# Sixteen first expert weight slots, router logits on halves, and the first weight split of each next stage ahead of the last outputs

## Chip, cores and metric

One core of a Trainium2 chip. The metric is the device time of one launch in microseconds (us), lower is better; the median of three runs of the kernel before is 1925.8 us.

## What is computed

A (256 tokens x 1024) float32 tensor goes through two blocks. The first has an adaptive-norm mixer (neighbourhood attention over latent and context tokens, a Fourier part, a short convolution, then an output projection) and a mixture of 32 experts: a router picks one of four groups of eight for each token and the two best experts in it, and `y += combine * ((silu(t @ w_gate[e]) * (t @ w_up[e])) @ w_down[e])`. The second block is a chain of six stages, each on an RMS-normed copy of x and added back:

```python
x = x + 0.5 * swiglu(rmsnorm(x, g), ffn_w_in, ffn_w_out)   # FFN, four times in all
x = x + dilated_window_attention(rmsnorm(x, g), ...)       # after the first FFN
x = x + latent_attention(rmsnorm(x, g), ...)               # after the third FFN
```

The order of the stages is FFN, dilated attention, FFN, FFN, latent attention, FFN. An FFN has 2816 hidden channels. All weights are float32 in HBM; the expert weights alone are 192 loads of 1 MB (1024 KB each), six for an expert.

## The kernel before, in words

Each engine has one instruction stream written out by hand, and semaphores tie them: SyncE (SP) issues nearly all DMAs, in program order, each behind the wait for its buffer; ScalarE (ACT), VectorE (DVE), GpSimd (POOL) and TensorE (PE) each run mixer, experts and then the six stages.

**Mixer to router.** At the mixer's end x is updated in four pieces; each of the two 128-token tiles is turned by eight PE transposes (`turn_x`), copied out of PSUM in two halves of four blocks (for tile 1 on DVE, line 2136) and multiplied with the router weights (`router(t)`, line 1669, eight k blocks). Line 2141 scales the logits, and a chain of small DVE operations picks the experts. PE's gather of line 1950 and the first expert product of line 1976 come after it.

**Experts.** `passes` runs 16 steps of two experts. A step needs 12 loads of 1 MB (m = 0 to 3 gate, 4 to 7 up, 8 to 11 down) in 12 slots over RAW, SPLIT and R. PE frees slots in pairs: four increments of `used` in `gate_up` (line 1976) and two in `down_product` (line 2037). `load` (line 1787) issues a load; `step_loads` waits for `used` of the step before, slot by slot, in order of m. Before the experts start, SP loads the 12 of step 0, and m = 0 and 1 of step 1 into two further places, `MORE`. From step 2 on, the loads for m wait until step 1 has used its m, wherever that stood.

**From the experts to the first FFN.** ACT squares both tiles of x and both of x times the final gain (XNF, line 2205) with running sums (line 2113, four instructions); POOL makes the two norms out of the sums (lines 2124 to 2130); DVE scales XNF into XN (line 119), then XNF into x (line 121).

**Stage entry** (`norm_and_transpose`). Per tile: ACT squares x with a sum (line 97), POOL makes rstd in two instructions (lines 109 and 111), DVE scales x into XN (line 125), PE transposes (line 137), ACT writes XH, the float32r high part, block by block (line 100), DVE writes XL, the rest (line 129), and PE's first products start block by block behind XL. Weights are split in the same way: ACT copies a chunk of RAW into HI, DVE subtracts into LO, and each product is three matmuls (HI x XH, HI x XL, LO x XH). The split of the next stage's first chunk stands at the entry: `first_high` on ACT behind the stage's last work and ahead of the squares, `first_low` on DVE in two parts, one between the additions to x and XN, one after XN. The chunk is 2048 columns for an FFN (lines 178 and 183), 1920 + 1152 for dilated (673, 679), 2016 + 672 for latent (743, 749).

**FFN.** Eleven iterations, each for two halves j of 128 hidden channels: `gate_up` (line 255, 48 matmuls), silu on ACT (203), product on DVE (228), its high and low parts (205, 230), `down` (line 265, 12 matmuls). `high_parts` (178, 198) and `low_parts` (189, 222) split gate/up and down weights; SP reloads each part of RAW (lines 169, 172) when its LO is written. PE ends an FFN with gate_up(1), down(0), down(1), and DVE adds the result to x (line 244). Before an FFN's first loads SP waits for all parts of both RAW buffers. On DVE, at an FFN's start, the order is low of down(0), low of gate/up(1), low of down(1), first product; ACT writes high of gate/up(1) after XH and after high of down(0).

Of the kernel before, what the change touches and what calls it, by code (L numbers as in the profile page):

```python
# [23 lines left out]
D = 1024  # L24
# [4 lines left out]
FF = 2816  # L29
# [33 lines left out]

def at_least(eng, sem, value):

    if not isinstance(value, int) or value > 0:
        eng.wait_ge(sem, value)
# [16 lines left out]
def norm_and_transpose(nc, M, n, g0, first_high, first_low):  # L84
# [28 lines left out]
    def dve():  # L113
        if n:
            first_low(0)
        if n == 0:
# [3 lines left out]
            for t in range(NT):  # L120
                v.tensor_scalar(X[:, t], M.XNF[:, t], M.RSB[:, t:t + 1], None, ALU.mult).then_inc(M.x_ready, 2)
        else:
# [3 lines left out]
            first_low(1)  # L126
# [17 lines left out]
def ffn(nc, M, n_norm, f, w_in, w_out, raw_free):  # L144
# [34 lines left out]

    def first_low(part):  # L180
        at = slice(D * part, D * part + D)
        v.wait_ge(s.gu_hi[0], u0 + 1)
        m = v.tensor_tensor(M.LO[:, 0, at], M.RAW[:, 0, at], M.HI[:, 0, at].bitcast(f32), ALU.subtract)
        if part:
            m.then_inc(s.gu_lo[0], 1)
# [6 lines left out]
    def act():  # L192
# [14 lines left out]
        high_parts(0, 0, first=True)  # L207
        high_parts(1, 0)
        silu(0, 0)
        with a.Fori(1, FF_TWICE) as i:  # L210
# [3 lines left out]
            silu(0, i)  # L214
        silu(1, FF_TWICE - 1)

    def dve():
# [14 lines left out]
        low_parts(0, 0, first=True)  # L232
        low_parts(1, 0)
        hidden(0, 0)
        with v.Fori(1, FF_TWICE) as i:
# [3 lines left out]
            hidden(0, i)  # L239
        hidden(1, FF_TWICE - 1)  # L240
# [47 lines left out]
def dilated(nc, M, n_norm, w_in, w_out, raw_free):  # L288
# [238 lines left out]
    def act():  # L527
# [37 lines left out]
        for f in range(3):  # L565
            turned_out(LAST, 1, f)
# [2016 lines left out]
```

## Time and profile before

| | |
|---|---|
| Median of three runs | 1925.8 us (1925.66 to 1926.97) |
| The profiled execution | 1925.49 us, span 1923.7 us, mean granted TensorE clock 0.981 |
| PE busy | 1821.4 us, 95% of the span |
| DVE, ACT, POOL busy | 917.8, 724.9, 108.6 us |
| Mean DMA rate | 229 GB/s; about 422 GB/s through most of the experts |

Stages by the profile: mixer to about 207 us, router to 218, experts to 691, the six stages from 699, 895, 1211, 1406, 1603 and 1726. An idle time is shown with what ended it; a row of a timeline gives start, duration, engine, line, operation, tiles and shapes, the count of merged instructions, and in brackets the idle time before it. A row of the chain of waits gives start, duration and what ran, with the number of instructions.

### The profile page before, as it was taken

Reading aid. Unit: us, or ns where it says so; the run is one execution under the profiler, and the core shown is the slowest. Engines: PE = TensorE matmul, PEld = TensorE weight load, DVE = VectorE, ACT = ScalarE, POOL = GpSimd, SP = SyncE. Lnnn points to the kernel's source line nnn. Section 1 sums busy time; section 2 is a strip of 40 time slices with the busy share of each in tenths; the row PEclk is TensorE's granted clock in tenths of the full one; section 3 lists DMA queues with packets and bytes.
Section 4 is the critical chain, followed back from the end, with each engine's and each line's share of the span. In section 5 each row is a group of like instructions: output and inputs, shape, how many; then the busy total and the mean of one; then the engine's idle time right before and its main releaser. Section 6 shows DMA issues by size and latency. Waiting matters only on the chain.

```text
span 1923.7 us, 29661 instructions
## 1 busy us (share of the span) xinstructions
PE 1821.4 (95%) x11474; PEld 1418.9 (74%) x11474; DVE 917.8 (48%) x1290; ACT 724.9 (38%) x1159; POOL 108.6 (6%) x113
## 2 busy tenths in 40 slices
PE   5989899999999979999999999999999998899998
PEld 3966544434444359998899996899989997759998
DVE  4863312212122155455877773554554554635454
ACT  2343222212112144444555552444444443634433
POOL 1010000000000000001212211000000001200000
PEclk8999899999999989999999999999999999999999
DMA  9875599999999965665754542466466555026653
GB/s 377 299 247 202 203 414 421 421 422 422 422 422 422 422 190 175 196 178 165 220 151 114 149 110 66 145 183 195 132 197 195 177 180 209 2 74 188 195 177 108
DMA packets 317319, 441.89 MB, mean 230 GB/s; under 512 B 11845, under 2 KB 270405, under 8 KB 289349
## 3 DMA queue, kind: packets, MB, share of 16 engines
q1 hardware_dynamic: 314424, 431.59, 64.5%
q0 software_dynamic: 2560, 8.40, 1.3%
q10 hardware_dynamic: 272, 1.05, 0.2%
q8 instruction: 40, 0.66, 0.1%
q14 instruction: 23, 0.19, 0.0%
HBM read 439.95 MB, written 1.05 MB: 229 GB/s over the span
## 4 chain that ended last, share of the span: by engine, by line
PE 77%; DMA 13%; DVE 4%; ACT 2%; POOL 1%; issue 1%; SPq 0%; DVEq 0%; POOLq 0%; ACTq 0%
PE PS L255 26%; PE PS L265 12%; DMA R<-w_up 11%; PE PS L349 10%; PE PS L1976 7%; PE PS L1583 4%; PE PS L2037 3%; PE PS L1950 2%; PE PS L636 1%; PE PS L1719 1%; PE PS L1042 1%; PE PS L421 1%; DMA R<-w_down 1%; PE PS L495 1%; PE PS L478 1%
## 5 line engine op out<-in xcount | busy, mean ns | idle before, releaser
L255 PE MATMUL PS<-XH,HI 128*128 128x256 f32 x1408 | 400.3, 284 | 2.3 <-DVE XL L129 1.2
L255 PE MATMUL PS<-XL,HI 128*128 128x256 f32 x1408 | 399.5, 284 | 0.0
L255 PE MATMUL PS<-XH,LO 128*128 128x256 f32 x1408 | 399.4, 284 | 0.0
L255 PEld LDWEIGHTS PS<-XH,HI 128*128 128x128 f32 x1408 | 271.1, 193 | 7.2 <-issue 2.5
L255 PEld LDWEIGHTS PS<-XL,HI 128*128 128x128 f32 x1408 | 271.2, 193 | 3.1
L255 PEld LDWEIGHTS PS<-XH,LO 128*128 128x128 f32 x1408 | 271.1, 193 | 0.0
L189 DVE TENSOR_TENSOR LO<-RAW,HI 128x2048 fp32r<-128x2048 f32 x84 | 192.6, 2293 | 117.4 <-ACT HI L178 117.4
L198 ACT ACTIVATE HI<-RAW 128x1024 fp32r<-128x1024 f32 x88 | 93.6, 1064 | 289.5 <-PE PS L265 289.5
L222 DVE TENSOR_TENSOR LO<-RAW,HI 128x1024 fp32r<-128x1024 f32 x88 | 107.8, 1225 | 190.9 <-ACT HI L198 190.9
L1976 PE MATMUL PS<-SPLIT,ARENA 128*64 128x512 f32 x512 | 170.0, 594 | 11.8 <-DMA R<-w_up 11.8
L178 ACT ACTIVATE HI<-RAW 128x2048 fp32r<-128x2048 f32 x88 | 167.8, 1906 | 3.5 <-issue 2.1
L265 PE MATMUL PS<-HI,HH 128*128 128x512 f32 x352 | 138.0, 392 | 0.0
L265 PE MATMUL PS<-LO,HH 128*128 128x512 f32 x352 | 138.0, 392 | 0.0
L265 PE MATMUL PS<-HI,HL 128*128 128x512 f32 x352 | 136.9, 389 | 0.0
L349 PE MATMUL PS<-HI,XL 128*128 128x384 f32 x384 | 134.4, 350 | 2.4 <-DVE LO L336 2.2
L349 PE MATMUL PS<-HI,XH 128*128 128x384 f32 x384 | 129.0, 336 | 0.0
L349 PE MATMUL PS<-LO,XH 128*128 128x384 f32 x384 | 128.9, 336 | 0.0
L1976 PEld LDWEIGHTS PS<-SPLIT,ARENA 128*64 128x64 f32 x512 | 53.7, 137 | 85.6 <-issue 58.8
L1881 DVE TENSOR_TENSOR ARENA<-ARENA,PS 128x512 f32<-128x512 f32 x16 | 17.4, 1086 | 195.0 <-ACT ARENA L1829 195.0
L1976 PE MATMUL PS<-RAW,ARENA 128*64 128x512 f32 x368 | 109.1, 592 | 0.0
L2037 PE MATMUL PS<-R,ARENA 128*64 128x512 f32 x480 | 106.3, 595 | 0.1
L1976 PEld LDWEIGHTS PS<-RAW,ARENA 128*64 128x64 f32 x368 | 34.7, 137 | 70.3 <-issue 70.2
(350 smaller groups left out, 2951.7 us busy)
## 6 DMA issues: line engine op xcount, KB each, us to landing
RAW<-ffn_w_in SPq DMA_DIRECT2D x176, 512.0 KB, 5.0
R<-w_down SPq DMA_DIRECT2D x64, 1024.0 KB, 16.6
SPLIT<-w_up SPq DMA_DIRECT2D x48, 1024.0 KB, 22.6
RAW<-w_gate SPq DMA_DIRECT2D x46, 1024.0 KB, 19.5
RAW<-ffn_w_out SPq DMA_DIRECT2D x88, 512.0 KB, 3.6
RAW<-a_w_in SPq DMA_DIRECT2D x69, 512.0 KB, 5.2
R<-w_ada SPq DMA_DIRECT2D x24, 1024.0 KB, 11.2
SPLIT<-w_gate SPq DMA_DIRECT2D x16, 1024.0 KB, 23.1
```

Source lines behind the costliest of these rows:

```text
L178: a.activation(M.HI[:, j, 0:2048], M.RAW[:, j, 0:2048], ACT.Copy).then_inc(s.gu_hi[j], 1)
L189: v.tensor_tensor(M.LO[:, j, 0:2048], M.RAW[:, j, 0:2048], M.HI[:, j, 0:2048].bitcast(f32), ALU.subtract).then_inc(s.gu_lo[j], 1)
L198: a.activation(dn(M.HI, j), dn(M.RAW, j), ACT.Copy).then_inc(s.dn_hi[j], 1)
L222: v.tensor_tensor(dn(M.LO, j), dn(M.RAW, j), dn(M.HI, j).bitcast(f32), ALU.subtract).then_inc(s.dn_lo[j], 1)
L255: m = e.matmul(GU[j][:, T * q:T * q + T], gu(w, j)[:, q, k, :], x[:, k, :], start=(k == 0 and n == 0), stop=(k == KT - 1 and n == 2))
L265: m = e.matmul(Y[:, 2 * t + q], h[:, j, 128 * t:128 * t + 128], dn(w, j)[:, 512 * q:512 * q + 512], start=first and n == 0, stop=last and ...
L349: m = e.matmul(FB[t][:, 0:AW], x[:, k, 128 * t:128 * t + 128], part(w, slot)[:, k].rearrange("p g n -> p (g n)"), start=(k == 0 and n == 0 ...
L421: return e.matmul(SCORES[h][t][:, g * w:(g + 1) * w], QT[64 * h:64 * h + 64, j, g, 128 * t:128 * t + 128], KTT[64 * h:64 * h + 64, j, g, 0 ...
L1583: mm = e.matmul(FB[n % 2][:, 256 * m:256 * m + 256], l, r, start=(k == 0 and q == 0), stop=(k == KT - 1 and q == 2))
L1950: m = e.matmul(PS[:, 4 + k // 4, 128 * (k % 4):128 * (k % 4) + 128], XN[:, t, 128 * k:128 * k + 128], M.OH[:, par, t], start=t == 0, stop= ...
L1976: mm = e.matmul((GB, UB)[m // 4][CAP * x:CAP * x + CAP], M.XG[:, k, CAP * x:CAP * x + CAP], w[x][:, 512 * kk:512 * kk + 512], start=k == 0 ...
L2037: mm = e.matmul(PS[CAP * x:CAP * x + CAP, 2 + q, :], M.HT[:, 128 * f + CAP * x:128 * f + CAP * x + CAP], w[x][:, at:at + 512], start=f == ...
```

## The change

- **Experts.** `MORE` has four places: the two new ones lie over SPARE (XL and its neighbours) and over the end of R and the head of MASK. m = 2 of step 1 is loaded ahead of m = 7 of step 0, m = 3 ahead of m = 8, behind waits for the last gate rows (`gb_done`, `rows_in`). `step_loads` for step 1 starts at m = 4.
- **Router.** `router(1)` waits for each half of the copied tile on its own.
- **Experts to first FFN.** The fourth square with its sum is a tensor_tensor_reduce on DVE. DVE's subtraction for the first chunk comes after XN, in one instruction, in place of x's scaling; x is scaled in the FFN's own DVE stream, behind the low part of gate/up(1), and ACT waits for that ahead of its first silu.
- **Stage entries.** `first_high` and `first_low` of the next stage stand ahead of the last silu (ACT) and the last hidden product (DVE) of an FFN, ahead of the last output copy and the additions to x in the attentions. Dilated and latent chunks go in two parts: the late one (`high`, `low`) stays at the entry, ahead of the squares on ACT and behind XN on DVE. For an FFN, high of gate/up(1) is written between the squares and XH, and low of gate/up(1) comes first behind XL.
- **FFN loads.** Each part of RAW is waited for on its own.

The latent functions change as the dilated ones shown. The diff, cut:

```diff
     def act():
-        if n:
-            first_high()
+        late.high()
         for t in range(NT if n else 0):
             a.wait_ge(M.x_ready, 4 * n + 2 * t + 2)
             at_least(a, M.squared, NT * (n - 1) + t)
             a.activation(M.JUNK[:], X[:, t], ACT.Square, scale=D ** -0.5, accum_out=SS[:, t:t + 1]).then_inc(M.squared, 1)
+        late.second_high()
         for k in range(KT):
             a.wait_ge(M.turned, 4 * n + k // 2 + 1)
             a.activation(XH[:, k], TRB[k // 2][:, T * (k % 2):T * (k % 2) + T], ACT.Copy,
...
     def dve():
-        if n:
-            first_low(0)
         if n == 0:
             v.wait_ge(M.mix.rs, 10)
             for t in range(NT):
                 v.tensor_scalar(XN[:, t], M.XNF[:, t], M.RSB[:, 2 + t:3 + t], None, ALU.mult).then_inc(M.xn_done, 1)
-            for t in range(NT):
-                v.tensor_scalar(X[:, t], M.XNF[:, t], M.RSB[:, t:t + 1], None, ALU.mult).then_inc(M.x_ready, 2)
+            late.first_low()
         else:
             for t in range(NT):
                 v.wait_ge(M.rstd, 4 * (n - 1) + 2 * t + 2)
                 v.tensor_scalar(XN[:, t], X[:, t], RS[:, t:t + 1], None, ALU.mult).then_inc(M.xn_done, 1)
-            first_low(1)
+            late.low()
         for k in range(KT):
             v.wait_ge(M.xh_done, KT * n + 2 * (k // 2) + 2)
             v.scalar_tensor_tensor(XL[:, k], TRB[k // 2][:, T * (k % 2):T * (k % 2) + T],
...
 
     def sync():
+        def load(j, i, gu_free, dn_free):
+            gu_free(i)
+            for q in range(2):
+                sp.dma_start(gu(M.RAW, j)[:, q], w_in_v[:, :, bass.ds(i * 256 + (j * 128 + q * FF), 128)]
+                             ).then_inc(s.gu_in[j], 16)
+            dn_free(i)
+            sp.dma_start(dn(M.RAW, j), w_out_v[bass.ds(i * 2 + j, 1)].rearrange("a p n -> p (a n)")
+                         ).then_inc(s.dn_in[j], 16)
+
         for j in range(2):
-            for wait in raw_free:
-                wait(sp, j)
-        with sp.Fori(0, FF_TWICE) as i:
+            load(j, 0, lambda i: raw_free[0](sp, j), lambda i: raw_free[-1](sp, j))
+        with sp.Fori(1, FF_TWICE) as i:
             for j in range(2):
-                sp.wait_ge(s.gu_lo[j], i + (u0 + 1))
-                for q in range(2):
-                    sp.dma_start(gu(M.RAW, j)[:, q], w_in_v[:, :, bass.ds(i * 256 + (j * 128 + q * FF), 128)]
-                                 ).then_inc(s.gu_in[j], 16)
-                sp.wait_ge(s.dn_lo[j], i + (u0 + 1))
-                sp.dma_start(dn(M.RAW, j), w_out_v[bass.ds(i * 2 + j, 1)].rearrange("a p n -> p (a n)")
-                             ).then_inc(s.dn_in[j], 16)
+                load(j, i, lambda i: sp.wait_ge(s.gu_lo[j], i + (u0 + 1)), lambda i: sp.wait_ge(s.dn_lo[j], i + (u0 + 1)))
...
-        high_parts(0, 0, first=True)
-        high_parts(1, 0)
+        for j in range(2):
+            high_parts(j, 0, first=True)
+        if f == 0:
+            a.wait_ge(M.x_ready, 4)
         silu(0, 0)
         with a.Fori(1, FF_TWICE) as i:
             high_parts(0, i)
             silu(1, i - 1)
             high_parts(1, i)
             silu(0, i)
+        M.after(n_norm).first_high()
...
-        low_parts(0, 0, first=True)
-        low_parts(1, 0)
+        gu_low(1, 0)
+        for t in range(NT if f == 0 else 0):
+            v.tensor_scalar(X[:, t], M.XNF[:, t], M.RSB[:, t:t + 1], None, ALU.mult).then_inc(M.x_ready, 2)
+        for j in range(2):
+            low_parts(j, 0, first=True)
         hidden(0, 0)
         with v.Fori(1, FF_TWICE) as i:
             low_parts(0, i)
             hidden(1, i - 1)
             low_parts(1, i)
             hidden(0, i)
+        M.after(n_norm).first_low()
         hidden(1, FF_TWICE - 1)
...
@@ -564,6 +572,7 @@
             exponent(LAST, 1, t)
         for f in range(3):
             turned_out(LAST, 1, f)
+        M.after(n_norm).first_high()
         output(LAST, 1)
...
@@ -602,6 +611,7 @@
         for t in range(NT):
             shifted(LAST, 1, t)
             divided(LAST, 1, t)
+        M.after(n_norm).first_low()
         add_output(nc, M, s, v)
...
+    def first_high(late):
+        (lo, hi), used, sem = ((EARLY, M.ffn.gu_used, s.w_in[0]), (LATE, M.ffn.dn_used, M.late_in))[late]
+        a.wait_ge(used[0], FF_TWICE + 1)
+        a.wait_ge(sem, 48)
+        a.activation(part(M.HI, 0)[:, lo:hi], part(M.RAW, 0)[:, lo:hi], ACT.Copy).then_inc(s.w_hi[0] if late else M.mix.xh, 1)
+
+    def first_low(late):
+        lo, hi = (EARLY, LATE)[late]
+        v.wait_ge(*((s.w_hi[0], 1) if late else (M.mix.xh, 2 * KT + 4)))
         m = v.tensor_tensor(part(M.LO, 0)[:, lo:hi], part(M.RAW, 0)[:, lo:hi], part(M.HI, 0)[:, lo:hi].bitcast(f32), ALU.subtract)
-        if half:
+        if late:
             m.then_inc(s.w_lo[0], 1)
...
 
         def router(t):
             for k in range(KT):
+                if t and k % 4 == 0:
+                    e.wait_ge(s.tm, 2 * KT + 2 + k // 4)
                 mm = e.matmul(PS[:, 2 + t, 0:NL], M.XT2[:, k, 128 * t:128 * t + 128], M.WRS[:, k, :],
                               start=k == 0, stop=k == KT - 1)
...
         turn_x(1, (0, 1))
-        e.wait_ge(s.tm, 2 * KT + 3)
         router(1)
...
-    MORE = [M.XT2.rearrange("p k t -> p (k t)"), M.SLOT14]
+    MORE = [M.XT2.rearrange("p k t -> p (k t)"), M.SLOT14, M.SPARE[:, 512:512 + SR], M.R_MASK[:, 5 * SR:6 * SR]]
+    MORE_IN = [M.mix.w_first[0], M.mix.w_first[1], M.mix.x_in, M.mix.c_in]
...
@@ -1801,13 +1815,17 @@
                     if m == 3:
                         sp.wait_ge(M.mix.fb_full, N_USES)
                     if m == 7:
+                        load(1, 2, MORE[2], MORE_IN[2])
                         sp.wait_ge(M.att.pt_full, 16)
                     if m == 8:
+                        sp.wait_ge(M.mix.gb_done, 4)
+                        sp.wait_ge(M.moe.rows_in, 16 * 12)
+                        load(1, 3, MORE[3], MORE_IN[3])
                         sp.wait_ge(M.mix.y_done, 4)
                     load(0, m)
                 M.router_read(sp)
-                for m in range(len(MORE)):
-                    load(1, m, MORE[m], M.mix.w_first[m])
+                for m in range(2):
+                    load(1, m, MORE[m], MORE_IN[m])
                 step_loads(0, 1, 0, done=len(MORE))
...
-        M.first_high()
+        M.after(-1).first_high()
         for n, (x, sums) in enumerate(((M.X, M.SS), (M.XNF, M.SSB))):
-            for t in range(NT):
+            for t in range(NT - n):
                 a.wait_ge(s.fin, 1 + n * (1 + t))
                 a.wait_ge(M.mix.sq, 4 + NT + 2 * n + t)
...
-        p.wait_ge(M.mix.sq, 4 + 3 * NT)
+        p.wait_ge(M.mix.sq, 4 + 3 * NT - 1)
+        p.wait_ge(s.fin, 4)
...
         v.wait_ge(M.mix.cx_in, 32)
         for t in range(NT):
             v.tensor_tensor(M.XNF[:, t], M.X[:, t], M.NFR, ALU.mult).then_inc(s.fin, 1)
-        for part in range(2):
-            M.first_low(part)
+        v.wait_ge(s.fin, 3)
+        v.tensor_tensor_reduce(out=M.YS, in0=M.XNF[:, 1], in1=M.XNF[:, 1], scale=1 / D, scalar=0.0, op0=ALU.mult, op1=ALU.add,
+                               accum_out=M.SSB[:, 1:2]).then_inc(s.fin, 1)
```

## Rows read from the trace of the kernel before

**Rows 1.** Page, parts 4 and 2: the chain that ended last; GB/s in 40 slices

```profile
PE 77%; DMA 13%; DVE 4%; ACT 2%; POOL 1%; issue 1%; SPq 0%; DVEq 0%; POOLq 0%; ACTq 0%
...
GB/s 377 299 247 202 203 414 421 421 422 422 422 422 422 422 190 175 196 178 165 220 151 114 149 110 66 145 183 195 132 197 195 177 180 209 2 74 188 195 177 108
```

**Rows 2.** Timeline of SP: DMA issues of expert weights around the first steps

```profile
230.80 0.33 SPq L1787 DMA_DIRECT2D RAW<-w_gate  x1
...
234.23 3.76 SPq L1787 DMA_DIRECT2D SPLIT<-w_up  x3
...
246.21 4.33 SPq L1787 DMA_DIRECT2D R<-w_down  x4
```

**Rows 3.** Busy time by stretch: us, PE, PEld, DVE, ACT, POOL, PEclk, DMA, GB/s

```profile
245.00:250.00 5.00, 5.00 (x26) 1.72 (x24) 0.35 (x1) 0.00 (x0) 0.00 (x0) 1.00 0.93 344
```

**Rows 4.** Timeline of DVE and PE: second token tile's router logits

```profile
207.43 1.29 DVE L2136 COPY ARENA<-PS 128x512 f32<-128x512 f32 x2 [0.76 <-PE PS L1663]
...
208.78 1.98 PE L1669 MATMUL PS<-ARENA 128*128 128x36 f32 x16 [0.94 <-DVE ARENA L2136]
```

**Rows 5.** Timelines of DVE, ACT, POOL: from the experts to the first FFN

```profile
694.49 2.35 DVE L183 TENSOR_TENSOR LO<-RAW,HI 128x1024 fp32r<-128x1024 f32 x2
...
695.88 1.06 ACT L2113 ACTIVATE ARENA<-ARENA 128x1024 f32<-128x1024 f32 x1
...
695.84 1.05 POOL L2125 TENSOR_SCALAR RSB<-SS 128x2 f32<-128x2 f32 x1
...
697.45 1.01 POOL L2130 TENSOR_TENSOR RSB<-RSB,HF 128x4 f32<-128x4 f32 x1
```

**Rows 6.** Timeline of DVE: a tensor_tensor_reduce, in the dilated stage

```profile
937.97 0.96 DVE L448 CUSTOM_DVE_ANT_0 ARENA<-PS,MASK 128x768 f32<-128x768 f32 x1 [1.21 <-PE PS L421]
```

**Rows 7.** Timeline of PE: start of the first FFN's second gate-and-up product

```profile
709.90 0.39 PE L255 MATMUL PS<-XH,HI 128*128 128x256 f32 x1 [0.51 <-DVE LO L189]
```

**Rows 8.** Timelines of POOL and DVE: first norm tile where the dilated attention starts

```profile
892.03 2.20 POOL L109 TENSOR_SCALAR RS<-SS 128x1 f32<-128x1 f32 x1 [193.57 <-ACT ARENA L97]
...
892.04 2.15 DVE L679 TENSOR_TENSOR LO<-RAW,HI 128x1920 fp32r<-128x1920 f32 x1
```

**Rows 9.** Timelines of POOL and DVE: the same where the second FFN starts

```profile
1209.22 0.19 POOL L109 TENSOR_SCALAR RS<-SS 128x1 f32<-128x1 f32 x1 [42.34 <-ACT ARENA L97]
...
1209.49 0.55 POOL L111 TENSOR_TENSOR RS<-RS,HF 128x1 f32<-128x1 f32 x1
...
1210.71 0.75 DVE L125 TENSOR_SCALAR ARENA<-X,RS 128x1024 f32<-128x1024 f32 x1
```

**Rows 10.** Timeline of POOL: starts of third FFN, latent attention, fourth FFN

```profile
1404.23 1.27 POOL L109 TENSOR_SCALAR RS<-SS 128x1 f32<-128x1 f32 x1 [192.08 <-ACT ARENA L97]
...
1599.67 2.31 POOL L109 TENSOR_SCALAR RS<-SS 128x1 f32<-128x1 f32 x1 [192.09 <-ACT ARENA L97]
...
1725.26 0.58 POOL L109 TENSOR_SCALAR RS<-SS 128x1 f32<-128x1 f32 x1 [0.89 <-ACT ARENA L97]
```

**Rows 11.** Chain of waits and timeline of ACT: the end of the second FFN

```profile
1398.12 3.44 PE PS L265 x15
...
1398.16 0.38 ACT L203 ACTIVATE ARENA<-PS 128x256 f32<-128x256 f32 x1 [2.59 <-PE PS L255]
...
1400.81 1.92 ACT L178 ACTIVATE HI<-RAW 128x2048 fp32r<-128x2048 f32 x1 [1.36 <-DMA RAW<-ffn_w_in]
```

**Rows 12.** Page, part 5: the low part of 2048 FFN weight columns

```profile
L189 DVE TENSOR_TENSOR LO<-RAW,HI 128x2048 fp32r<-128x2048 f32 x84 | 192.6, 2293 | 117.4 <-ACT HI L178 117.4
```

**Rows 13.** Chain of waits: first gate-and-up products of third and fourth FFN, and a later one

```profile
1410.90 12.67 PE PS L255 x96
...
1426.32 5.75 PE PS L255 x48
...
1729.55 13.53 PE PS L255 x96
```

**Rows 14.** Busy time by stretch (columns as in rows 3): inside the fourth FFN's first product

```profile
1730.00:1732.00 2.00, 2.00 (x11) 2.00 (x11) 2.00 (x6) 2.00 (x5) 0.00 (x0) 0.50 1.07 312
```

More of the change, by code:

```diff
@@ L61, with __init__ @@
     pass
+class Parts:
+    def __init__(self, first_high, first_low, high=None, low=None, second_high=None):
+        nothing = lambda: None
+        self.first_high, self.first_low = first_high, first_low
+        self.high, self.low, self.second_high = high or nothing, low or nothing, second_high or nothing
 def at_least(eng, sem, value):
@@ L667, in pe @@
             out(n, range(KT - 1, KT)).then_inc(s.y_done, 1)
-    def first_high():
-        for (lo, hi), used, sem in ((EARLY, M.ffn.gu_used, s.w_in[0]), (LATE, M.ffn.dn_used, M.late_in)):
-            a.wait_ge(used[0], FF_TWICE + 1)
-            a.wait_ge(sem, 48)
-            m = a.activation(part(M.HI, 0)[:, lo:hi], part(M.RAW, 0)[:, lo:hi], ACT.Copy)
-        m.then_inc(s.w_hi[0], 1)
-    def first_low(half):
-        lo, hi = (EARLY, LATE)[half]
-        v.wait_ge(s.w_hi[0], 1)
+    def first_high(late):
[6 more added lines that the diff above has]
+        v.wait_ge(*((s.w_hi[0], 1) if late else (M.mix.xh, 2 * KT + 4)))
         m = v.tensor_tensor(part(M.LO, 0)[:, lo:hi], part(M.RAW, 0)[:, lo:hi], part(M.HI, 0)[:, lo:hi].bitcast(f32), ALU.subtract)
-        if half:
+        if late:
             m.then_inc(s.w_lo[0], 1)
-    return sync, act, pool, dve, pe, first_high, first_low
+    return sync, act, pool, dve, pe, Parts(*(lambda late=late, f=f: f(late) for late in range(2) for f in (first_high, first_low)))
 def add_output(nc, M, s, v):
@@ L968, in act @@
                 turn_out(n + 1)
+            if n == PAIRS:
+                M.after(n_norm).first_high()
             if n:
@@ L1006, in dve @@
             divided(n, 1)
+        M.after(n_norm).first_low()
         for n in range(4):
@@ L1084, in pe @@
             out(n, range(7, 8)).then_inc(s.y_done, 1)
-    return sync, act, pool, dve, pe, first_high, first_low
+    return sync, act, pool, dve, pe, Parts(*(lambda late=late, f=f: f(late) for late in range(2) for f in (first_high, first_low)))
 def rope_tables(nc, M):
@@ L2257, in program @@
         M.HI, M.LO = sb("HI", [128, 2, SLOT], f32r), sb("LO", [128, 2, SLOT], f32r)
+        with nc.sbuf_tensor("R_MASK", [128, 11776 + N_MASK], f32) as M.R_MASK:
+            pass
         M.R = sb("R", [128, 11776])
@@ L2434, in program @@
         M.XN, M.OT, M.JUNK = xn, ot, junk
-        phases = []
+        phases, all_parts = [], []
+        M.after = lambda n: all_parts[n + 1] if n + 1 < len(all_parts) else Parts(nothing, nothing)
         n_ffn = 0
@@ L2439, in program @@
             if kind == "ffn":
-                sync, act, dve, pe, high, low = ffn(nc, M, n, n_ffn, A["ffn_w_in"][n_ffn // 2, n_ffn % 2], A["ffn_w_out"][n_ffn // 2, n_ffn % 2],
+                sync, act, dve, pe, parts = ffn(nc, M, n, n_ffn, A["ffn_w_in"][n_ffn // 2, n_ffn % 2], A["ffn_w_out"][n_ffn // 2, n_ffn % 2],
                                          before)
@@ L2445, in program @@
             elif kind == "dilated":
-                sync, act, pool, dve, pe, high, low = dilated(nc, M, n, A["a_w_in"], A["a_w_out"], before)
+                sync, act, pool, dve, pe, parts = dilated(nc, M, n, A["a_w_in"], A["a_w_out"], before)
                 before = [after_dilated]
             else:
-                sync, act, pool, dve, pe, high, low = latent(nc, M, n, A["b_w_in"], A["b_w_q_up"], A["b_w_kv_up"], A["b_w_out"], before)
+                sync, act, pool, dve, pe, parts = latent(nc, M, n, A["b_w_in"], A["b_w_q_up"], A["b_w_kv_up"], A["b_w_out"], before)
                 before = [after_latent]
-            if n == 0:
-                M.first_high, M.first_low = high, low
-            n_act, n_pool, n_dve, n_pe = norm_and_transpose(nc, M, n, KT * n, high, low)
+            all_parts.append(parts)
+            n_act, n_pool, n_dve, n_pe = norm_and_transpose(nc, M, n, KT * n, parts)
             phases.append((sync, n_act, act, n_pool, pool, n_dve, dve, n_pe, pe))
```

32 lines of the change are left out of this document (13 added, 19 removed).

## The prediction

> **What bounds the kernel now.** The first view is the chain that ended last, with the DMA rate beneath it [rows 1]: PE carries 77% of the end and DMA 13%, and that 13% is the second half of the experts, where the rate stands at 422 GB/s, slice after slice. So only two kinds of change can pay: an earlier start of the steady stream of expert loads, and shorter stretches in which PE has nothing. The second kind stands at the stage entries, where POOL, ACT and DVE make the norm while PE rests. The next views are therefore SP's timeline at the start of the experts [rows 2] and the timelines of POOL, DVE and ACT at each entry [rows 5, 8 to 10]. The reader is to see there one thing above all: POOL's first instruction of a norm, one column wide, takes 0.19 us at one entry [rows 9] and 2.20, 1.27 and 2.31 us at three others [rows 8, 10]. At those three a DVE subtraction of the next weight chunk starts with it, and it ends with the subtraction [rows 8].
>
> **Sixteen slots: 0.** A load is 1.049 MB, at 422 GB/s 2.49 us, so two loads out of the stream promise 5.0 us. But look at the issues [rows 2]. Before, SP has m = 2 at 230.80, m = 4 at 234.23, and the four w_down loads at 246.21, each when PE has freed its slot. Six loads fill 14.9 us, about 232 to 247, and the stream then runs dry for a moment: 344 GB/s in 245 to 250, a share of 0.93 [rows 3]. From 246.21 on it never stops. With the change four loads start at 234.23 and are done by about 245.5; the w_down loads still come at 246.21, since PE frees their slots no sooner, and everything behind them is as before. The early loads buy idle time of the DMA engines, not time of the stream. They cost nothing either: they go out while PE is bound by its own work in the mixer, and each delays at most the load behind it by 2.5 us, long before PE asks for that one. The new waits in SP's stream (last gates, gate rows) stand ahead of one that ends later, the last output's.
>
> **Router on halves: 0.65.** The copy of the second tile is two instructions in 1.29 us, and PE's 16 passes, 1.98 us, start behind both [rows 4]. Now the first eight start behind the first: half of 1.29, 0.65 us, sooner, and the last eight are not late (0.99 against 0.65). Picks, gather, every `used` and with them the w_down issue and the stream all shift by 0.65.
>
> **Experts to first FFN: 1.05 + 0.5.** POOL's pow (697.45 to 698.46) waits for the fourth square, 695.88 to 697.0 with its sum, and for the instruction of line 2125, held until 696.89 beside DVE's two subtractions [rows 5]. The square goes to DVE at 694.6. A tensor_tensor_reduce of 768 columns took 0.96 us [rows 6]; at its pace 1024 take 1.3 with the sum: 695.9. Line 2125 then needs 0.19, as a free one does [rows 9], the addition behind it as much, and pow 1.01: 697.4 with the gaps for 698.46, 1.05 us. The bounds: 1.2 if POOL's two first instructions run beside the new one, 0 if it takes as long as square and hold together.
> Here the Trainium skill speaks against the move: "SBUF — State Buffer", section "Who interferes with whom", says that a DVE instruction with two SBUF inputs and a GpSimd one that reads SBUF exclude each other for a whole instruction. By it the new DVE instruction holds line 2125 as the subtraction did and the sum keeps 1.05; without it the term would be 1.2. The rows of 2.20 beside 2.15 agree with it.
> Behind XN, the FFN's second product waits 0.51 us for its low part [rows 7]. High moves ahead of XH, low to the front behind XL, so that wait goes: 0.5. What DVE does before is moved, not removed: x's scaling (two at 0.75, as the like in rows 9) and two low parts (1024 columns, 1.2 each by rows 5) now stand in front of the first hidden product. They are done some 4 us after PE has begun gate_up(1), which takes 5.75 [rows 13], so that product covers them; ACT's new wait for x ends sooner still, and behind it hangs only the silu.
>
> **Dilated entry: 2.0.** Line 109 falls from 2.20 to 0.19 [rows 8, 9]: 2.0 on the path, and the second tile follows 1.5 behind the first as before. **Latent entry: 2.1**, 2.31 to 0.19; **third FFN: 1.1**, 1.27 to 0.19 [rows 10]. **Second FFN: 1.1.** Its line 109 is free already, but XN starts at 1210.71 behind a subtraction while pow was done at 1210.04 [rows 9]: 0.6; and its gap before the second product is the one of rows 7 again: 0.5. **Fourth FFN: 0.4**, the second tile's 0.58 to 0.19 [rows 10]: its transposes, not the first tile's, end the wait there.
>
> **What the moved split costs.** In three FFN ends it stands before the last silu and product. Take the second FFN: ACT is free for 2.59 us before its last silu at 1398.16, and the high part takes 1.92 [rows 11]: no delay. DVE's low part takes 2.29 [rows 12] and ends at 1399.8 (1395.57 + 1.92 + 2.29), while the product would have started at 1398.6. Product, high and low part, each about 0.4 by the silu's 0.38, follow in 1.3: 1401.1. PE has down(0), 12 of the matmuls that chain counts at 0.23, from 1398.12 to 1400.87 [rows 11], and then waits: 0.25. For latent (2016 columns) 0.15, for dilated (1920) 0.0. So -0.4; between 0 and -2.5 (nothing hidden). In the attentions both engines rest there while PE works through the output product. Loads: each FFN's first ones are asked for part by part, so sooner than before; nothing else stands in SP's queue then.
>
> **The clock: 1.2.** The granted clock halves when PE rests, and stays at 0.50 for a while after PE is back: in the fourth FFN's first product it is 0.50 in 1730 to 1732, PE fully busy [rows 14]. The same 96 matmuls took 12.67 and 13.53 us at two entries [rows 13] and 96 at the later pace of 5.75 for 48 would take 11.5 [rows 13]: so up to 2.0 lies in it, per entry. PE's rest shrinks by 2 us at dilated and latent, by 1 or less elsewhere. Where the low stretch ends is not mine to place; over six entries 0 to 5 can come back, or 1 be lost if stretches fall worse. I take a fifth of the six entries' 6: 1.2.
>
> **The sum.** 0.65 + 1.55 + 2.0 + 1.1 + 1.1 + 2.1 + 0.4 - 0.4 = 8.5, with the clock 9.7. The profiled execution took 1925.5 us; so 1915.8 us. The median of three is 1925.8, the same but for 0.3.
>
> **Rivals.**
> 1. *The slots do pay*, in full 5.0 on top: 1910.8. For: 2 MB less in a stream bound by DMA. Against: the dip of rows 3, and one issue time that PE sets. 6%.
> 2. *POOL is not freed by the move*, because its long first instruction has another cause than DVE (a cold start after 190 us without work): then 2.0 + 2.1 + 1.1 stay, 5.2: 1921. Against: rows 9, also after a long rest, 0.19. 4%.
> 3. *Given back.* The attentions' first weight chunks or the last DVE chains end at their old times, a load or DVE's next chain being late next: half of 4.1 goes, with part of the clock: 1919. For: PE waits for LO once more in the dilated stage. Against: that LO hangs on the same start. 8%.
> 4. *Slower: the copy in front of the last silu waits for its load.* ACT is in order; behind it hang silu, product, down(1) and the stage's end. Its slack is 2.59 - 1.92 = 0.67 us; from there each us that the load is late is one of PE's, at three ends. If the third FFN's load landed when it does now, 1400.8 [rows 11], copy, low part and product would put PE at 1406.3 for 1400.9, 5.4 us. Three times it is 16.2, less 8.5: 1933. It decides from 2.8 us beyond the slack each (8.5 in all). Against: only the third FFN's copy waits for a DMA at all before, and that load's waits are the ones now split. 2%.
>
> **Numbers.** Forecast 80%, 1915.8 us. About 0.2%, 3.9 us, is what a measurement of this kernel tells from no change. Faster by more (under 1921.9) hold the forecast, rivals 1 and 3 and half of 2: 0.95. Within: the rest of 2, and mishaps of the clock: 0.03. Slower: 0.02. The range: the sum's low ends (reduce 0.5 less, hidden products 2 more, clock -1) give 1920; its high end with 5 of the clock 1912. With rival 1 and 3 partly inside, 1911.8 to 1919.8.
>
> **What the profile after would show.** Right: line 109 at about 0.2 us at the first tile of all five entries; no 0.5 us before the first and second FFN's second product; the w_down issue still about 15.4 us behind the one at 230.80's place (now missing), that is 0.65 earlier than 246.21, with a longer pause in the DMA before it; the gather 0.65 earlier; PE's down(1) up to 0.3 late at the second FFN's end. Wrong: last expert load landing more than 2 us earlier than the shift of the gather; line 109 still over 1 us; ACT waiting for a DMA ahead of a last silu. The stages' starts tell each term apart.

## The result, and the profile after

The changed kernel took 1919.7 us in the median of seven runs (1918.5 to 1921.1) where the kernel before took 1927.0 in the same session (seven runs, 1925.7 to 1928.3): ratio 0.9963, 95% interval 0.9953 to 0.9973. That is 7.2 us, faster by more than the 0.2% that the prediction named, and 2.5 us less than its 9.7. The profiled execution of the changed kernel took 1919.7 us too, that of the kernel before 1925.5, less than any of its seven runs; so the two traces, with spans of 1917.9 and 1923.7 us, are only 5.8 us apart.

The page first, parts 4 and 2, against [rows 1]:

```profile
PE 77%; DMA 13%; DVE 4%; ACT 2%; issue 2%; POOL 1%; SPq 0%; DVEq 0%; POOLq 0%; ACTq 0%
...
GB/s 378 300 248 225 187 405 421 422 422 422 422 422 422 422 203 179 196 182 163 220 147 117 144 151 48 130 184 193 178 155 188 178 188 210 2 88 176 196 177 107
```

Nothing has changed hands: the stream of expert loads still sets the second half of the experts at 422 GB/s, PE the rest. So the difference has to be read at the places that the prediction named, one by one.

**POOL is freed.** Timeline of POOL at the dilated entry, against [rows 8]:

```profile
888.99 0.19 POOL L118 TENSOR_SCALAR RS<-SS 128x1 f32<-128x1 f32 x1 [193.02 <-ACT ARENA L105]
```

2.20 us has become 0.19, after the same long rest of 193 us, with no DVE subtraction beside it. PE's first product of the stage starts 2.29 us earlier against the end of the stage before it.

**But the product that it frees runs slowly.** Busy time by stretch (columns as in rows 3) of the kernel after, in the dilated entry, behind that stage's wait for its second low parts, and in the third FFN's entry:

```profile
893.00:901.00 8.00, 7.74 (x34) 7.37 (x33) 5.93 (x10) 5.94 (x10) 0.00 (x0) 0.67 0.74 197
914.00:920.00 6.00, 4.81 (x19) 4.81 (x20) 5.83 (x7) 2.21 (x1) 2.73 (x2) 0.72 0.66 175
...
1404.00:1412.00 8.00, 7.72 (x41) 7.35 (x42) 6.39 (x10) 4.92 (x10) 0.00 (x0) 0.61 0.00 0
```

The first and the third of these stretches in the kernel before:

```profile
893.00:901.00 8.00, 5.03 (x21) 4.66 (x22) 5.94 (x10) 3.16 (x10) 3.08 (x4) 0.57 0.18 50
...
1404.00:1412.00 8.00, 4.77 (x21) 4.40 (x22) 5.82 (x10) 3.89 (x12) 3.11 (x4) 0.62 0.45 136
```

They had mean clocks of 0.57 and 0.62, nearly the same, but PE was busy in 5.03 and 4.77 us of them; now it is busy in 7.74 and 7.72. The low stretch (0.50, that is 1.2 of 2.4 GHz) is still there, and what has moved under it is work instead of rest. The second line is a low stretch that the kernel before did not have (1.00 in 914 to 920). The chain of waits shows the price, against [rows 13]:

```profile
915.19 6.00 PE PS L357 x24
...
1406.24 13.51 PE PS L263 x96
```

Those 24 took 4.44 us before. The third FFN's 96 start 4.66 us earlier than before and end 3.82 earlier: the 0.84 between stayed with the clock. The same happened at the gather (the 32 products with which PE picks the tokens of the first expert), which starts 0.95 us earlier and ends 0.05 earlier:

```profile
217.57 6.12 PE PS L1968 x32
```

Before, this was 5.22 us.

So the gain comes and goes from stage to stage. PE's first product of the six stages starts 2.50, 5.31, 3.04, 4.66, 5.29 and 5.79 us earlier than before: the dilated stage takes 318.07 us from its first product to the next stage's (894.34 to 1212.41) where it took 315.80 (899.65 to 1215.45), and gives back 2.3 us.

**The gaps before the second products are gone**, where the clock lets it be seen. Chain, second FFN:

```profile
1212.41 11.90 PE PS L263 x96
```

There is no wait inside, where [rows 7] had 0.51 us.

**The split at an FFN's end costs more than forecast.** Timeline of PE at the end of the second FFN, against [rows 11]:

```profile
1396.67 0.39 PE L273 MATMUL PS<-HI,HL 128*128 128x512 f32 x1
1397.27 0.47 PE L273 MATMUL PS<-HI,HH 128*128 128x512 f32 x1 [0.21 <-DVE HL L234]
```

The wait is the forecast one and shows 0.21 us. But the 24 products around it (down(0) and down(1)) take 6.11 us from first start to last end, against 5.63 in one piece: behind a wait the next product no longer overlaps the last one's end, and its first is longer (0.47 for 0.39). So a wait shown as 0.21 costs 0.48.

**The slots did something.** Busy time by stretch at the place of [rows 3]:

```profile
245.00:250.00 5.00, 5.00 (x26) 1.72 (x24) 0.40 (x1) 0.00 (x0) 0.00 (x0) 1.00 0.74 261
...
246.00:247.00 1.00, 1.00 (x8) 0.39 (x6) 0.00 (x0) 0.00 (x0) 0.00 (x0) 1.00 0.12 49
```

the second of these stretches in the kernel before:

```profile
246.00:247.00 1.00, 1.00 (x8) 0.42 (x6) 0.00 (x0) 0.00 (x0) 0.00 (x0) 1.00 1.00 418
```

and the DMA issues of the four w_down loads, KB each and median us from issue to landing, of the kernel after, and then of the kernel before:

```profile
R<-w_down SPq DMA_DIRECT2D x4, 1024.0 KB, 6.7
```

```profile
R<-w_down SPq DMA_DIRECT2D x4, 1024.0 KB, 8.4
```

SP issues them at 246.16 where it was 246.21 [rows 2]: 0.05 us earlier, and not 0.65 with the router, since the gather gave that back to the clock. But before, they took 8.4 us to land, because a backlog stood in front of them: in 246 to 247 the DMA engines ran at a share of 1.00 and 418 GB/s. Now that stretch is nearly empty, 0.12 and 49 GB/s. The stream is ahead by the backlog, not by nothing.

### The profile page after: what moved, and what is told of

Read it like the earlier page. It is cut to its first block, busy times and chain, and to the rows that moved or that the text cites. A ratio compares the mean times of both kernels' runs of the same rounds, so it can differ in the third digit from the quotient of the medians.

```text
span 1917.9 us, 29592 instructions
## 1 busy us (share of the span) xinstructions
PE 1827.1 (95%) x11474; PEld 1422.1 (74%) x11474; DVE 918.9 (48%) x1288; ACT 723.3 (38%) x1157; POOL 100.3 (5%) x113
## 3 DMA queue, kind: packets, MB, share of 16 engines
q10 hardware_dynamic: 272, 1.05, 0.2%
HBM read 439.95 MB, written 1.05 MB: 230 GB/s over the span
## 4 chain that ended last, share of the span: by engine, by line
PE 77%; DMA 13%; DVE 4%; ACT 2%; issue 2%; POOL 1%; SPq 0%; DVEq 0%; POOLq 0%; ACTq 0%
PE PS L263 26%; PE PS L273 12%; DMA R<-w_up 11%; PE PS L357 10%; PE PS L1994 7%; PE PS L1595 4%; PE PS L2055 3%; PE PS L1968 2%; PE PS L646 1%; PE PS L1733 1%; PE PS L1054 1%; PE PS L429 1%; DMA R<-w_down 1%; PE PS L503 1%; PE PS L486 1%
## 5 line engine op out<-in xcount | busy, mean ns | idle before, releaser
L190 DVE TENSOR_TENSOR LO<-RAW,HI 128x2048 fp32r<-128x2048 f32 x88 | 201.6, 2291 | 137.9 <-ACT HI L186 137.9
L1994 PE MATMUL PS<-SPLIT,ARENA 128*64 128x512 f32 x504 | 166.4, 594 | 10.7 <-DMA R<-w_up 10.6
## 6 DMA issues: line engine op xcount, KB each, us to landing
R<-w_ada SPq DMA_DIRECT2D x24, 1024.0 KB, 11.1
```

What stands on the lines that cost most here:

```text
L190: v.tensor_tensor(M.LO[:, j, 0:2048], M.RAW[:, j, 0:2048], M.HI[:, j, 0:2048].bitcast(f32), ALU.subtract).then_inc(s.gu_lo[j], 1)
L1994: mm = e.matmul((GB, UB)[m // 4][CAP * x:CAP * x + CAP], M.XG[:, k, CAP * x:CAP * x + CAP], w[x][:, 512 * kk:512 * kk + 512], start=k == 0 ...
```

## The experiments

All times are medians. The first four ran beside the kernel before at 1927.4 us, the second four at 1927.9, the last four at 1930.3, so numbers are compared inside a group, and over groups by the ratio to the kernel before (the change itself: 0.9963).

**1. Without the two new slots** (the router halves and the rest stay):

```diff
-    MORE = [..., M.SLOT14, M.SPARE[:, 512:512 + SR], M.R_MASK[:, 5 * SR:6 * SR]]
+    MORE = [..., M.SLOT14]
```

> The changed kernel without its two new expert slots (the spare rows and the mask's columns), so that only two chunks of step 1's expert weights have a slot of their own; the rest of the change stays. The forecast had the slots at 0: 1919.7 us again, and the expert stream's last chunk lands as before. The reading of the two traces has them at 1.5: some 1921.2, with the expert phase's last chunk landing 1.5 us later. The rival with the slots in full: 1924.7. If the step 1 chunks decide nothing, all three lines of expert waits keep their times.

1919.8 us, ratio 0.9956 [0.9942, 0.9970]: not distinguishable from the change, so the rival with 5 us is out. Between 0 and 1.5 the runs can't tell, but the traces can: see below, behind experiment 12.

**2. The split back at the entries:**

```diff
     def act():
+        if n:
+            late.first_high()
         late.high()
 ...
-        M.after(n_norm).first_high()
         silu(1, FF_TWICE - 1)
```

(and the same for the low parts on DVE, and in both attentions)

> The changed kernel with the split of the next stage's first chunk put back behind the previous stage's end, at all five entries from the dilated stage on; the order of the parts inside the entries and the rest of the change stay. By the forecast's terms (dilated 2.0, latent 2.1, third feed-forward 1.1, second 0.6, fourth 0.4, less 0.4 for what the split costs where it now stands) it is 5.8 slower: 1925.5. By the traces the starts of the products moved by 6.5, of which some 3 to 4 were lost again to TensorE's clock: if that loss belongs to the change and not to this one execution, it is 2.5 to 3.5 slower, 1922.2 to 1923.2. If the split at the ends costs as much as it frees, 1919.7.

1926.6 us, ratio 0.9993 [0.9981, 1.0005], 0.0030 or 5.8 us above the change. That is the forecast 5.8, but partly by luck. It is not the order of before: here a whole low part of 2048 columns stands ahead of the normed rows, where before half of it did. At a steady clock that alone is 2.7 us at the second, third and fourth FFN (experiment 7), so this run prices the moves too high, and the clock blurs it.

**3. PE kept busy in the pauses.** Its products' results are unused:

```diff
+        for _ in range(8 if n else 0):
+            e.matmul(M.PS[:, 5, 0:128], M.ID[:], M.ID[:], start=True, stop=True)
         for t in range(NT):
             e.wait_ge(M.xn_done, NT * n + t + 1)
```

> The changed kernel with eight products of the identity with itself (results unused) in front of each of the five entries' transposes, in the 2.0 to 2.3 us in which TensorE waits for the first normed rows. If the low clock that follows a pause takes back part of the entries' gain, the granted clock stays at 1.00 across the entries and the time falls by 2 to 5 us: 1915 to 1918. If the clock falls for another reason, nothing changes or the eight products are in the way: 1919.7 to 1922, with the clock at 0.50 in the same stretches.

1914.4 us, ratio 0.9929 [0.9910, 0.9947], 6.5 us below the change by the ratios, and a little below the expected 1915 to 1918. The chain of this kernel, where the third FFN's first product starts:

```profile
1402.70 11.90 PE PS L265 x96
```

11.90 us against 13.51. Its busy time by stretch there:

```profile
1404.00:1412.00 8.00, 8.00 (x68) 8.00 (x67) 6.52 (x9) 4.38 (x6) 0.00 (x0) 1.00 0.23 65
```

68 products where the changed kernel had 41 in the same stretch (the entry begins 3.5 us earlier here), at a clock of 1.00 for 0.61, and the clock is 1.00 across all five entries. Two low stretches came anew, inside the latent stage (1615 to 1619 and 1636 to 1643). Work that computes nothing made the kernel faster, so the low clock behind the pauses is a cost on the path, not a by-product.

**4. A second use of the extra slots:** step 2's first four chunks ahead of step 1's later ones.

```diff
+                for m in range(len(MORE)):
+                    sp.wait_ge(s.used, m + 1)
+                    load(2, m)
                 step_loads(0, 1, 0, done=len(MORE))
+                step_loads(1, 0, 0, done=len(MORE))
+                step_loads(1, 1, 0)
```

> The changed kernel with one more use of the four extra slots: step 2's first four chunks are loaded into their own slots as soon as step 0 has used these, ahead of step 1's remaining chunks, so that the queue does not stand idle from 222 to 236 us. If the expert stream is what sets the pace until the last expert, as the trace suggests (4 chunks of 1 MB at 420 GB/s are 10 us, in the 14 us that the queue idles), the time falls by 8 to 10 us: 1910 to 1912. If TensorE sets the pace of the experts after all, as the forecast's mean share of 0.93 was read, it stays at 1919.7.

1915.6 us, ratio 0.9937 [0.9918, 0.9956]: faster, but my 8 to 10 us were wrong. The busy time by stretch tells why:

```profile
260.00:264.00 4.00, 4.00 (x22) 1.22 (x18) 0.00 (x0) 0.00 (x0) 0.00 (x0) 1.00 0.55 164
272.00:276.00 4.00, 4.00 (x20) 1.29 (x18) 0.93 (x3) 0.00 (x0) 0.00 (x0) 1.00 0.15 61
```

The queue's idle time moved from before 236 us to 260 and 272: the later loads go round twelve slots, which PE frees. A slot that serves once more gives its lead once, and only as far as the ring has room for the loads behind.

**5 and 6. Both kernels with fillers in all pauses over 0.9 us**, so that the change can be priced at a steady clock (a helper places n such products of the identity before a wait):

```diff
+def hold(M, e, n):
+    for _ in range(n):
+        e.matmul(M.PS[:, 5, 384:512], M.ID[:], M.ID[:], start=True, stop=True)
```

> The kernel before, with products of the identity with itself (results unused) in TensorE's pauses of over 0.9 us: 19 and 3 around the ranks of the experts, 32, 16, 9, 13, 17 and 10 in front of the six stages' transposes, 8 in the dilated stage's wait for its second low parts, 8, 6 and 3 in the latent stage. It keeps the clock up, so that it can be compared with the changed kernel with the same fillers, both without the clock's share. Its own time: 4 to 9 us below the kernel before if the low stretches behind the pauses cost it (1918 to 1923); 1927 if not.

> The changed kernel with the same fillers, fewer where its pauses are shorter (28, then 8 in front of the other five stages). Against the kernel before with fillers the clock is out of the difference. The forecast's sum without its clock term: 8.5 us faster. Summed over the two traces from stage to stage, without the stretches at 0.50: 9.2 us faster. If the change gained less in itself and the clock had no part in the miss: 6 to 7 us. Own time: 1909 to 1914 by the first two.

1924.2 and 1913.2 us: 10.9 apart, more than either sum. The fillers save the kernel before only 3.7 us, where 4 to 9 were expected.

**7. The split at the entries, with fillers:**

```diff
-        hold(M, e, [28, 8, 8, 8, 8, 8][n])
+        hold(M, e, [28, 16, 14, 17, 17, 14][n])
```

and the edit of experiment 2.

> The changed kernel with fillers, and with the split of each next stage's first chunk back behind the previous stage's end (16, 14, 17, 17 and 14 fillers there, as the pauses are longer). Against the changed kernel with fillers it shows what moving the five splits gains at a steady clock: by the forecast's terms 5.8 us (2.0, 2.1, 1.1, 0.6, 0.4, less 0.4 for the split where it now stands), by the traces 6.2. The rest up to the kernel before with fillers is then the router, the slots, the experts' end and the second product: 2.2 to 3.1. If most of the 6.8 us seen without fillers was the clock, it is under 4.

1921.4 us, 8.2 above experiment 6, where 5.8 or 6.2 was expected. So the moves gain at a steady clock too; the clock had hidden some of it. But not all of the 8.2 is theirs, because the whole low part ahead of the normed rows holds POOL and DVE longer than the half of the kernel before. POOL at the third FFN's entry of this kernel, where [rows 10] has 1.27:

```profile
1400.19 2.34 POOL L125 TENSOR_SCALAR RS<-SS 128x1 f32<-128x1 f32 x1 [190.83 <-ACT ARENA L112]
```

From DVE's last addition to x to PE's first product, this kernel takes 0.80, 1.07 and 0.79 us more than the kernel before with fillers (experiment 10) at the second, third and fourth FFN: 2.7 in all. That leaves 5.5 for the moves, and 5.4 rather than 2.8 for the rest up to experiment 5.

**8. The reload, with fillers** (the edit of experiment 4 on experiment 6):

```diff
+                    load(2, m)
```

> The changed kernel with fillers, and with step 2's first four chunks loaded ahead of step 1's later ones. The trace of this reload without fillers shows the queue idle at 260 to 264 and 272 to 278 us instead, and by 300 us only 0.3 MB more moved, so at a steady clock it is worth 0.3/0.42 = 0.7 us, 0.4 to 1.3. If the 4 us that it gained without fillers were the stream's, it is 4 us below the changed kernel with fillers.

1912.7 us, 0.5 below experiment 6, inside the spread of either. Most of the 4 us of experiment 4 was therefore not the stream's. Of the stream it can be 1.5 us (experiment 11). The two traces without fillers, experiment 4 and the changed kernel, are 2.7 us apart, and PE's busy time times one minus the granted clock, summed from 205 us on, is 1.4 us less in experiment 4 (17.9 for 19.3). So the stream's 1.5 and the clock's 1.4 account for the difference.

**9 and 10. Fewer fillers where they were late.** In experiments 5 and 6 they ran at the low clock into the work that they preceded.

```diff
-        hold(M, e, [28, 8, 8, 8, 8, 8][n])
+        hold(M, e, [10, 8, 8, 8, 8, 8][n])
```

and in the kernel before 12 for 32, and 12 for 19 ahead of the ranks.

> The changed kernel with fillers, but 10 instead of 28 in front of the first feed-forward stage: there the 28 began only after 3.57 us of TensorE's own issue time, ran at the low clock and ended 1.9 us after the normed rows were ready (16 transposes until 700.63 us where the experts' last product ended at 686.81, a distance of 13.8 us against 11.3 without fillers). Expected 2 to 3 us below the 1913.2 of the kernel with 28: 1910 to 1911.5. If the clock there matters more than the late end, it is slower: 1914.

> The kernel before with fillers, 12 instead of 32 in front of the first feed-forward stage and 12 instead of 19 ahead of the ranks of the experts, where its fillers had run 1.5 us into the gather. Against the changed kernel with 10 there it is the change at a steady clock, with less of the fillers' own delay than the first pair (1924.2 against 1913.2, 10.9 us). Forecast's sum 8.5; summed from the traces of the first pair, entry by entry, 11.0 to 12.0 (among it 0.8 in each of the third and fourth feed-forward's entries for the gap ahead of their second products, which the forecast had only in the first two). So 1920 to 1923.

1909.2 (1908.5 to 1910.1) and 1920.3 us (1917.3 to 1921.1): 11.1 apart. The second is as expected, the first 0.8 us below its range. The starts of PE's first product of each stage, from the two timelines, give the change term by term:

| first product of | before, with fillers | after, with fillers | earlier by |
|---|---|---|---|
| last expert's down product | 677.80 | 675.15 | 2.65 |
| first FFN | 701.43 | 697.47 | 3.96 |
| dilated attention | 897.34 | 890.83 | 6.51 |
| second FFN | 1212.18 | 1205.31 | 6.87 |
| third FFN | 1407.13 | 1398.90 | 8.23 |
| latent attention | 1603.13 | 1592.41 | 10.72 |
| fourth FFN | 1725.16 | 1714.10 | 11.06 |

Of the 2.65, 2.07 are there when the experts begin. Only 0.6 of that is the router's; the rest is the mixer, which ended earlier, and a low stretch at 211 to 215 us that experiment 10 had and 9 had not, so this pair flatters the change by about 1 us (2.65 where router and slots give 1.75). In the next row another 0.3 is the fillers': the 16 transposes behind them took 2.27 us in experiment 10 and 1.93 in 9. Behind the last row there is one more term, inside the fourth FFN. The chain of experiment 10, and then of experiment 9:

```profile
1729.46 2.30 DVE LO L195
...
1731.81 6.02 PE PS L261 x48
```

```profile
1714.10 11.90 PE PS L269 x96
```

At a steady clock the low part holds the second product of the third and fourth FFN too: 1725.16 to 1737.83 is 12.67 us, against 11.90, so 0.77 each. In the kernel before, the low clock stretched the first 48 products there and hid the wait [rows 13].

**11. Without the two new slots, with fewer fillers** (the edit of experiment 1 on experiment 9):

```diff
-    MORE = [..., M.SLOT14, M.SPARE[:, 512:512 + SR], M.R_MASK[:, 5 * SR:6 * SR]]
+    MORE = [..., M.SLOT14]
```

> The changed kernel with fewer fillers and without its two new expert slots. Forecast's 0: the same time as with them. By the queue's bytes (after 300 us the changed kernel has moved 0.15 MB more than the kernel before): 0.15/0.42 = 0.4 us slower. By the two profiled executions' last chunks: 1.5 us slower. The rival in full: 5 us slower.

1911.5 us (1910.5 to 1912.9), 2.3 slower than experiment 9. Not all of it is the slots: its expert products begin at 222.69 us and those of experiment 9 at 221.03, since its low stretch fell on the gather, so up to 1.7 us is the clock's. For the slots I took how far the stream stands behind the first expert product, in every kernel with a profile: the landing of one late w_up load less that product's start. In the chain of the kernel after it is the load that lands at 522.86 + 25.50 = 548.36:

```profile
522.86 25.50 DMA R<-w_up
```

That is less 223.62, the start of the first expert product. The five kernels with two extra slots have 325.23 to 326.67 us, mean 325.81; the seven with four have 324.56 to 324.74, mean 324.66; the two with the reload 323.2 and 323.0. So the two slots are worth 1.15 us (with a spread of 1.4 us among the kernels without them), and the reload 1.5 more.

**12. The early low part in two pieces**, around the last hidden product:

```diff
-        M.after(n_norm).first_low()
+        M.after(n_norm).low_half(0)
         hidden(1, FF_TWICE - 1)
+        M.after(n_norm).low_half(1)
```

> The changed kernel with fewer fillers, and with the early low part of the next stage's first chunk at each feed-forward stage's end in two pieces, one ahead of the last hidden product and one behind it, in VectorE's wait for the first sum. The low part ahead of the last hidden product delayed the last down products by 0.26 to 0.49 us at the first three of these ends (by the traces with fillers 0.34, 0.49 and 0.43). If that is the split's price there, this is 0.9 to 1.3 us faster than the same kernel with one piece. The forecast had 0.4 for it. If the second piece makes the sums late, nothing or up to 1 us slower.

1908.6 us (1906.9 to 1909.6), ratio to the kernel before 0.9891 [0.9873, 0.9910]: the fastest of all, though 0.6 below experiment 9 is inside the spread. In the traces the dilated stage, third FFN and latent attention start nearer to the stage before by 0.24, 0.47 and 0.40 us, 1.1 in all, as expected. It is the version to keep: fillers and halves, with the change.

## Why the prediction was wrong in its size

The sign, the place and most of the mechanism held, but the time was 3.9 us above the forecast (1919.7 for 1915.8), almost at the upper edge of the range. Two errors of opposite sign make it up: the structure gave more than 8.5, and the clock took where it should have given. That the time still fell inside the range is luck in part.

- **The clock: forecast +1.2, measured about -3 to -5. This is the step that failed.** With fillers the change gives 11.1 us (experiments 9 and 10, about 1 of it by favour of that pair) or 10.9 (5 and 6), in the plain kernels 7.2: some 3 to 4 us by the medians went to the clock. The profiles of the plain kernels say the same: PE's busy time times one minus the granted clock, summed by stretches of 1 us from the router (205 us) on, is 15.5 us before and 19.3 after. The 3.9 more lie around the gather (0.9), in the dilated stage (2.5) and in the third FFN's entry (0.5). Ahead of 205 us, in the mixer's own work, it is 8.6 before and 6.6 after, with no gain to show for it but 0.4 us. The forecast reasoned that less rest means less low clock. The traces show that pauses of 1.95 to 2.3 us remain at every entry and that the low stretch follows them as before; a shorter pause only puts products where rest was. Bounds of "0 to 5 back, or 1 lost" left the real case out. How much of the 3.9 belongs to the change, and how much to where the stretches happened to fall, stays open: experiments 4 and 8 (some 4 us and 0.5 us for the same edit) suggest that the placement alone moves some us.
- **Slots: forecast 0, measured 1.15.** The rows' mean share of 0.93 in 245 to 250 was read as a stream run dry at 246.21. It was still full from 246 to 247, and the loads issued at 246.21 stood behind a backlog, 8.4 us to land for 6.7. The 5 us of rival 1 are excluded: PE's pace, not the number of loads, sets when the later ones go out.
- **Router on halves: forecast 0.65.** In the plain kernels the gather starts 0.95 earlier, some 0.4 of which is the mixer's, which ended earlier in this execution, so 0.6; then 0.90 of it went to the clock inside the gather (6.12 for 5.22). Right in itself, worth nothing on the path there.
- **Experts to first FFN: forecast 1.05, measured 0.96 in the plain traces** (3.27 less 1.54 at the stream's end and 0.77 of the gap), and 1.3 with fewer fillers, of which 0.3 is theirs. The new square on DVE took 1.22 us, for 1.3, and POOL's instruction of line 2142 beside it 1.25, as the forecast had it with line 2125 held. Timeline of DVE and of POOL, kernel after, against [rows 5, 6]:

```profile
693.05 1.22 DVE L2226 CUSTOM_DVE_ANT_0 ARENA<-ARENA 128x1024 f32<-128x1024 f32 x1
```

```profile
693.07 1.25 POOL L2142 TENSOR_SCALAR RSB<-SS 128x2 f32<-128x2 f32 x1 [484.66 <-ACT ARENA L2131]
694.41 0.19 POOL L2143 TENSOR_SCALAR RSB<-SS 128x2 f32<-128x2 f32 x1
```

  Two POOL instructions of the same form, one behind the other: 1.25 us beside DVE's reduce, 0.19 once it has ended. That agrees with the Trainium skill, "SBUF — State Buffer", section "Who interferes with whom", by which a DVE instruction with two SBUF inputs shuts out a GpSimd one that reads SBUF for its whole length. With the 0.19 us at the dilated entry it settles rival 2.
- **Gap before the second product: forecast 0.5 at two FFNs, measured 0.77 at all four.** Twice the wait was read (0.51) and not its cost: the 96 products with a wait take 12.67, without 11.90. At the other two the forecast saw none, since it read them only as 96 at a low clock. This alone is 2.1 us of structure that the sum lacked.
- **Dilated 2.0, latent 2.1, third FFN 1.1, second 0.6, fourth 0.4:** from the table, taking out gaps and splits, 2.0, 2.15, 1.1, 0.4, 0.3. Right, but for 0.2 at the second.
- **The moved split: forecast -0.4 (0.0, 0.25, 0.15), measured -1.2** (0.25, 0.49, 0.43, by the same table and the products' ends). Place and order right, size too small: the wait costs its restart too. Experiment 12 gives it back.
- **Rivals.** 1 and 2 fell as said. 3, given back at the attentions, came nearest in time (1919), but not by its mechanism: the wait for LO is the same 2.16 us; what was given back was clock, behind that wait. 4 did not occur: no copy ahead of a last silu waits for its load.

The measured terms give router 0.6, slots 1.15, entry 1.0 to 1.3, gaps 4 x 0.77 = 3.1, dilated 2.0, second 0.4, third 1.1, latent 2.15, fourth 0.3, splits -1.2: together 10.6 to 10.9, against the 8.5 of the forecast and the 10.9 and 11.1 of the two pairs of medians (about 10 for the second pair without what flatters it). The five moved splits are 4.75 of it and the rest 5.9 to 6.2, near the 5.5 and 5.4 of experiment 7. The clock then took some 3 to 4 by the medians, and 4.8 by the two plain traces, which are 5.8 us apart.

## What to carry to other kernels

Price a shortened pause in two steps: what the chain gains at a steady clock, and what runs in the low stretch that follows, because a pause of 2 us can still bring one and the gain is then spent at half speed; unused products in the pause are a cheap test, and here also a remedy. Count a wait of PE by the distance from the first product's start to the last one's end, with and without it, not by the idle time shown. When loads go round a ring of slots, look at what the queue still has to move when the next issue comes, and not at a mean share, to see whether fewer bytes help.

## What the runs showed of the hardware

- In pauses of about 2 us ahead of the five stages behind the first FFN, PE's clock fell to 0.50 and stayed there in the first products behind (changed kernel); with PE busy in the pause, it stayed at 1.00 (experiments 3 and 5 to 12). That costs the changed kernel 5.3 us (1919.7 less 1914.4) to 6.5 (by the ratios). Not every such pause brought it: behind the wait of 2.16 us for the dilated stage's second low parts the clock fell in the changed kernel (0.72 in 914 to 920), but it stayed at 1.00 behind the same wait of 2.17 us in the kernel before and in experiment 3.
- A wait of PE that shows 0.21 us lengthens a row of 24 products by 0.48; one of 0.51 a row of 96 by 0.77.
- In front of the first FFN's transposes, fillers that waited for nothing began only 3.5 to 4.0 us after the last expert product. The timeline of PE in experiment 6 gives PE's own issue as what ended the idle time:

```profile
690.38 8.51 PE L75 MATMUL PS<-ID 128*128 128x128 f32 x56 [3.57 <-issue]
```

  What PE does in that time no run here shows; 28 fillers, at 0.15 us for each of the 56 instructions and half clock, ended after the normed rows were ready, which is why 10 were faster.
- One edit, the reload, gave 4.1 us in plain kernels (1919.7 less 1915.6; 5.0 by the ratios) and 0.5 with fillers, while the seven runs of the changed kernel lie within 2.6 us. The low stretches lie at different places in different kernels. Only one execution of each has a trace, so it is not shown that they keep their places from run to run.
